# Gate map of one dense block built from one-hot rows on TensorE instead of by indirect writes

### What is the reference?

```python
def peer(x, w_q, sub_keys, u_emb, v_emb):
    ...
    eidx = jnp.take_along_axis(cidx, sel, axis=-1).reshape(N, PEER_HEADS * PEER_TOPK)
    gate = jax.nn.softmax(sc, axis=-1).reshape(N, PEER_HEADS * PEER_TOPK).astype(x.dtype)
    ...
    def block(args):
        xk, ek, gk = args
        a = jnp.einsum('nd,ned->ne', xk, u_emb[ek])
        coef = jax.nn.gelu(a, approximate=False) * gk
        return jnp.einsum('ne,ned->nd', coef, v_emb[ek])
```

### Which lines change?

Block 2 of the dense blocks (`HOT_BLOCKS = 1`) no longer uses indirect writes or `total_gate`. TensorE turns its picked keys `i1`, `i2` and its gates so that picks lie on partitions and frames in columns. For each frame DVE then makes a one-hot row of `i1` and one of `i2` for each of its 128 picks (bf16, 128 wide, 16 frames an instruction), multiplies the second by the gate, split in three bf16 parts, and TensorE multiplies the two: a 128x128 matrix of gates per frame, in 3 matmuls (384 for the block). This happens in 8 steps of 16 frames, one after every second up tile. ACT copies four banks of PSUM a step into a staging buffer (keys by 32 frames), and SyncE stores it into the gate map in 16 DMAs, one per up tile from the 8th on; each run of contiguous bytes in the map is 32 frames of 4 bytes. The 256 indirect writes of blocks 0 and 1, and their totals, are spread over 98 of the 104 up tiles instead of ten per tile, with four in flight. The zeros cover 256 frames instead of 384. The picked keys of all blocks are kept.

```diff
+HOT_BLOCKS = 1
+WRITTEN_BLOCKS = DENSE_BLOCKS - HOT_BLOCKS
+GATE_STEP, BANKROWS, PARTS, CHUNK_FRAMES, PIECES = 16, 4, 3, 32, 4
...
-                sp.dma_start(gates_d[:, rows], zeros[:].unsqueeze(1).broadcast_to([P, ZERO_ROWS, DENSE])).then_inc(zeroed, 16)
+                sp.dma_start(gates_d[:, rows, 0:WRITTEN], zeros[:].unsqueeze(1).broadcast_to([P, ZERO_ROWS, WRITTEN])).then_inc(zeroed, 16)
...
-    TOTALS = 10
-    IN_FLIGHT = 6
+    WRITES = WRITTEN_BLOCKS * SLOTS
+    LAST_TOTAL = TILES - 6
+    IN_FLIGHT = 4
...
+            def one_hots(n):
+
+                if n:
+                    dve.wait_ge(hot_done, n)
+                else:
+                    dve.wait_ge(spread, 2 + PARTS)
+                keys_b = gm.iota_b[:].rearrange("p (q t) -> p q t", t=2).unsqueeze(1).broadcast_to([P, STEP, PAIRS, 2])
+                nc.vector.tensor_tensor(pairs(gm.one2[:]), keys_b, token(gm.twice[:, 1], n), ALU.is_equal).then_inc(one2_done, 1)
+                if n >= 2:
+                    dve.wait_ge(mapped, (n - 1) * banks)
+                nc.vector.tensor_tensor(pairs(gm.one1[:, n % 2]), keys_b, token(gm.twice[:, 0], n),
+                                        ALU.is_equal).then_inc(one1_done, 1)
+
+            def gate_parts(n):
+
+                dve.wait_ge(one2_done, n + 1)
+                dve.wait_ge(one1_done, n + 1)
+                for x in range(PARTS):
+                    last = nc.vector.tensor_tensor(pairs(gm.val2[:, n % 2, x]), pairs(gm.one2[:]), token(gm.g_twice[:, x], n),
+                                                   ALU.mult)
+                last.then_inc(hot_done, 1)
...
             ut.split_lo(nc.vector, dve, R + 1)
+            dve.wait_ge(turned, 1)
+            split_gates()
+            spread_pairs()
             for n in range(TILES):
                 if n + 2 < TILES:
                     ut.split_lo(nc.vector, dve, n + (R + 2))
-                for m in range(n * TOTALS, min((n + 1) * TOTALS, DENSE_BLOCKS * SLOTS)):
+                if n < 2 * STEPS:
+                    if n % 2 == 0:
+                        one_hots(n // 2)
+                    else:
+                        gate_parts(n // 2)
+                for m in range(totals_by(n), totals_by(n + 1)):
                     total_gate(m, *place(m))
...
+            def rows(n, par, first):
+                pe.wait_ge(hot_done, n + 1)
+                for r in range(STEP):
+                    q, at = divmod(r, BANKROWS)
+                    if at == 0 and not first:
+                        pe.wait_ge(staged, n * banks - (banks - 1 - q))
+                    out = psum[:, q, at * P:(at + 1) * P]
+                    for x in range(PARTS):
+                        last = nc.tensor.matmul(out, gm.one1[:, par, r], gm.val2[:, par, x, r], start=x == 0,
+                                                stop=x == PARTS - 1)
+                    if at == BANKROWS - 1:
+                        last.then_inc(mapped, 1)
+
+            turn_picks()
+            for par in range(2):
+                ut.product(nc, pe, x_hi, x_lo, R + par, par, False)
+            for step in range(2):
+                for par in range(2):
+                    ut.product(nc, pe, x_hi, x_lo, R + 2 + 2 * step + par, par, False)
+                rows(step, step, step == 0)
+            with pe.Fori(1, STEPS // 2) as it:
+                for step in range(2):
+                    for par in range(2):
+                        ut.product(nc, pe, x_hi, x_lo, it * 4 + (R + 2 + 2 * step + par), par, False)
+                    rows(it * 2 + step, step, False)
...
+            def copy_rows(n):
+
+                ch, at = n // inner, n % inner * STEP
+                if n % inner == 0 and ch >= 2:
+                    act.wait_ge(gates_stored[ch % 2], 16 * PIECES * (ch // 2))
+                for q in range(banks):
+                    act.wait_ge(mapped, n * banks + q + 1)
+                    nc.scalar.activation(
+                        gm.stage[:, ch % 2, :, at + q * BANKROWS:at + (q + 1) * BANKROWS].rearrange("p i n -> p n i"),
+                        psum[:, q, :].rearrange("p (n i) -> p n i", i=NKEYS), ACT.Copy).then_inc(staged, 1)
...
+            def store_gates(k):
+
+                ch, x = divmod(k, PIECES)
+                if x == 0:
+                    sp.wait_ge(staged, (ch + 1) * inner * banks)
+                keys_x = slice(x * piece, (x + 1) * piece)
+                frames_x = slice(WRITTEN + ch * CHUNK_FRAMES, WRITTEN + (ch + 1) * CHUNK_FRAMES)
+                sp.dma_start(gates_d[keys_x, :, frames_x].rearrange("i p n -> p i n"),
+                             gm.stage[:, ch % 2, keys_x]).then_inc(gates_stored[ch % 2], 16)
...
                 ut.store(sp, acts_d, acts_s, R + n)
+                if FIRST_STORE <= n < FIRST_STORE + STORES:
+                    store_gates(n - FIRST_STORE)
```

More of the change, by code:

```diff
@@ L74 @@
 SLOTS = PEER_HEADS * PEER_TOPK
+HOT_BLOCKS = 1
+WRITTEN_BLOCKS = DENSE_BLOCKS - HOT_BLOCKS
+WRITTEN = WRITTEN_BLOCKS * P
+HOT = HOT_BLOCKS * P
+GATE_STEP, BANKROWS, PARTS, CHUNK_FRAMES, PIECES = 16, 4, 3, 32, 4
 ZERO_ROWS = 4
@@ L211, in program @@
                 places = dict(v_row=sb("v_row", [P, SLOTS], U32, c=c), act_at=sb("act_at", [P, SLOTS], U32, c=c),
-                              gate_at=sb("gate_at", [P, DENSE_BLOCKS, SLOTS], U32, c=c))
-                expert = sb("expert", [P, DENSE_BLOCKS, SLOTS], c=c)
+                              gate_at=sb("gate_at", [P, WRITTEN_BLOCKS, SLOTS], U32, c=c))
+                expert = sb("expert", [P, WRITTEN_BLOCKS, SLOTS], c=c)
+                keys = sb("picked_keys", [P, NB, 2, PEER_HEADS, PEER_TOPK], c=c)
                 gates = sb("gates", [P, NB, PEER_HEADS, PEER_TOPK], c=c)
@@ L219, in program @@
                     with ExitStack() as c4:
-                        route(c4, x_hi, x_lo, places, expert, gates, zeroed, wq, ut, **base)
+                        route(c4, x_hi, x_lo, places, expert, keys, gates, zeroed, wq, ut, **base)
                 high.close()
@@ L224, in program @@
                 with ExitStack() as c2:
+                    totals = GateTotals(c2, sb)
+                    with ExitStack() as c3:
+                        gm = GateTiles(c3, sb)
                     dn = DownTiles(c2, sb, sb_high)
-                    experts(c2, x_hi, x_lo, h2, places, expert, gates, zeroed, ut, dn, ss_final, rstd_final, g_final, g_final_in, **base)
+                    experts(c2, x_hi, x_lo, h2, places, expert, keys, gates, zeroed, ut, totals, gm, dn, ss_final, rstd_final, g_final, g_final_in, **base)
             nc.clear_and_free_semaphores(in_phase + lasting)
@@ L1493, in store, with route @@
         sp.dma_start(acts_s[n], self.out[:, i, DENSE:FRAMES]).then_inc(self.sparse_stored[i], 16)
-def route(c, x_hi, x_lo, places, expert, gates, zeroed, wq, ut, nc, io, sem, sb, psum, ident, iota, gates_d, acts_d, acts_s, **_):
+def route(c, x_hi, x_lo, places, expert, keys, gates, zeroed, wq, ut, nc, io, sem, sb, psum, ident, iota, gates_d, acts_d, acts_s, **_):
     G = 4
@@ L1533, in route @@
     halves = [sb(f"hit_half{w}", [P, 2 * PEER_HEADS * K, w], BF16, c=c) for w in (8, 4, 2)]
-    picked = sb("picked", [P, 2, 2, PEER_HEADS, K], c=c)
-    zeros = sb("zeros", [P, DENSE], c=c)
+    zeros = sb("zeros", [P, WRITTEN], c=c)
     gsum = sb("gate_sum", [P, NB, PEER_HEADS], c=c)
@@ L1770, in sums @@
                     whole = into[:]
-                nc.vector.tensor_tensor(picked[:, b % 2].rearrange("p t h k -> p (t h k)"), whole[:, :, 0], whole[:, :, 1],
+                nc.vector.tensor_tensor(keys[:, b].rearrange("p t h k -> p (t h k)"), whole[:, :, 0], whole[:, :, 1],
                                         ALU.add).then_inc(picked_done, 1)
@@ L1775, in addresses @@
             def addresses(b):
-                i1, i2 = (picked[:, b % 2, t].rearrange("p h k -> p (h k)") for t in range(2))
+                i1, i2 = (keys[:, b, t].rearrange("p h k -> p (h k)") for t in range(2))
                 if b >= DENSE_BLOCKS:
@@ L1780, in addresses @@
                                                    op0=ALU.mult, op1=ALU.add)
-                number = expert[:, b] if b < DENSE_BLOCKS else sparse_expert[:]
+                number = expert[:, b] if b < WRITTEN_BLOCKS else sparse_expert[:]
                 nc.vector.scalar_tensor_tensor(out=number, in0=i2, scalar=float(P), in1=i1,
                                                op0=ALU.mult, op1=ALU.add).then_inc(placed, 1)
-                dve.wait_ge(placed, b + 1)
-                if b < DENSE_BLOCKS:
+                dve.wait_ge(placed, min(b, WRITTEN_BLOCKS) + 1)
+                if b < WRITTEN_BLOCKS:
                     nc.vector.tensor_scalar(places["gate_at"][:, b], number, float(DENSE), frame[:, b:b + 1],
@@ L1828, in _ @@
                 sums(b)
+                if b < WRITTEN_BLOCKS:
+                    addresses(b)
                 if b + 1 < NB:
-                    addresses(b)
                     low_u(sel_up + SEL * b + 4)
```

(113 more changed lines are left out.)

### What does the profiler show before the change?

One profiled execution on the slowest core, in us unless ns is written; L12 is line 12 of the kernel. 1 busy time (PEld: TensorE's weight loads), 2 busy tenths in 40 slices (PEclk: granted clock), 3 DMA queues, 4 the chain that ended last, 5 costly groups with the idle time before them and its releaser, 6 DMA issues.

```text
span 1739.4 us, 23686 instructions
## 1 busy us (share of the span) xinstructions
PE 1703.9 (98%) x7926; PEld 1406.3 (81%) x7926; DVE 1109.9 (64%) x2997; ACT 576.3 (33%) x925; POOL 916.0 (53%) x828
## 2 busy tenths in 40 slices
PE   8999999999999999999999999999999999999997
PEld 6877877878888878888888888888888888888886
DVE  4249968544789877777522222224788888888886
ACT  4333225333322322222222222224333333333333
POOL 3644400002354007777777777771777777777710
PEclk9999999999999999999999999999999999999999
DMA  5322231115677645545547544544999999999991
GB/s 161 105 61 58 65 68 49 45 61 197 212 268 237 223 141 146 146 146 146 145 145 244 145 145 146 144 145 150 385 391 386 368 369 371 365 376 370 364 336 49
DMA packets 182675, 351.05 MB, mean 202 GB/s; under 512 B 35600, under 2 KB 118928, under 8 KB 182448
## 3 DMA queue, kind: packets, MB, share of 16 engines
q1 hardware_dynamic: 147776, 282.74, 49.2%
q0 software_dynamic: 34816, 67.41, 10.8%
HBM read 289.04 MB, written 61.02 MB: 201 GB/s over the span
## 4 chain that ended last, share of the span: by engine, by line
PE 63%; DVE 0%; issue 0%; DVEq 0%; ACT 0%
PE psum L398 21%; PE psum L400 21%; PE psum L399 21%; DVE mixed L2021 0%; DVE mixed L1998 0%; DVEq L1945 0%; DVE rstd_final L810 0%; DVE rstd_final L816 0%; DVE rstd_final L812 0%; DVE rstd_final L814 0%; DVE rstd_final L808 0%; ACT rstd_final L2132 0%; DVE rstd_final L2007 0%; DVE rstd_final L2005 0%
## 5 line engine op out<-in xcount | busy, mean ns | idle before, releaser
L2207 POOL DMA_INDIRECT gate_map<-gate_total,gate_at x384 | 405.2, 1055 | 200.9 <-issue 114.3
L398 PE MATMUL psum<-x_hi,ts_hi_u 128*128 128x512 f32 x1024 | 399.3, 390 | 4.0 <-PEq L1568 2.3
L399 PE MATMUL psum<-x_lo,ts_hi_u 128*128 128x512 f32 x1024 | 398.6, 389 | 0.0
L400 PE MATMUL psum<-x_hi,ts_lo_u 128*128 128x512 f32 x1024 | 398.5, 389 | 0.0
L1456 DVE TENSOR_TENSOR ts_lo_u<-ts_raw_u,ts_hi_u 128x1024 fp32r<-128x1024 f32 x116 | 142.2, 1226 | 339.5 <-ACT ts_hi_u L1451 336.8
L398 PE MATMUL psum<-v_hi,c_hi 128*128 128x512 f32 x768 | 298.8, 389 | 0.0
L400 PE MATMUL psum<-v_hi,c_lo 128*128 128x512 f32 x768 | 298.8, 389 | 0.0
L399 PE MATMUL psum<-v_lo,c_hi 128*128 128x512 f32 x768 | 298.8, 389 | 0.0
L1487 ACT ACTIVATE ut_out_u<-psum 128x512 f32<-128x512 f32 x128 | 76.6, 598 | 494.4 <-PE psum L400 494.4
L2112 ACT ACTIVATE v_hi<-v_raw 128x1024 fp32r<-128x1024 f32 x128 | 135.9, 1061 | 312.9 <-PE psum L400 312.9
L398 PEld LDWEIGHTS psum<-x_hi,ts_hi_u 128*128 128x128 f32 x1024 | 192.2, 188 | 44.7 <-issue 2.7
(11 more groups left out here) (242 smaller groups left out, 2328.1 us busy)
## 6 DMA issues: line engine op xcount, KB each, us to landing
ts_raw_u<-in_peer_u SPq DMA_DIRECT2D x128, 512.0 KB
v_raw<-in_peer_v SPq DMA_DIRECT2D x128, 512.0 KB, 6.1
gate_map<-zeros SPq DMA_DIRECT2D x32, 768.0 KB, 6.6
up_acts<-ut_out_u SPq DMA_DIRECT2D x128, 192.0 KB, 1.9
act_in<-up_acts SPq DMA_DIRECT2D x128, 192.0 KB, 6.5
gate_in<-gate_map SPq DMA_DIRECT2D x128, 192.0 KB, 7.1
raw_in<-in_w_in SPq DMA_DIRECT2D x56, 256.0 KB, 2.8
ts_raw_wq<-in_peer_wq SPq DMA_DIRECT2D x16, 512.0 KB, 6.3
```

The lines of the kernel that those rows point to most:

```text
L398: nc.tensor.matmul(out, l_hi, r_hi, start=first, stop=False)
L399: nc.tensor.matmul(out, l_hi, r_lo, start=False, stop=False)
L400: return nc.tensor.matmul(out, l_lo, r_hi, start=False, stop=last)
L2207: nc.gpsimd.indirect_dma_start(gate_cells, bass.IndirectOffsetOnAxis(places["gate_at"][:, b, j:j + 1], 0), dn.total[:, b, j:j + 1], None). ...
```

### How long did it take before?

| what | before |
|---|---|
| median of 3 runs | 1742.22 us (1741.97 to 1742.33) |
| profiled execution: time, span | 1741.25 us, 1739.4 us |
| granted TensorE clock, share of full speed | 0.998 |
| PE busy, share of the span | 1703.9 us, 98% |
| DVE busy | 1109.9 us, 64% |
| ACT busy | 576.3 us, 33% |
| POOL (GpSimd) busy | 916.0 us, 53% |
| instructions | 23686 |

### Faster or slower?

Slower: a run takes 1.3% more time than it did.

The kernel after takes 1764.44 us (median of 6 runs, 1763.0 to 1767.4) beside 1742.1 us before (6 runs, 1741.82 to 1744.4). The ratio is 1.0127, 95% interval [1.0114, 1.014]: 22.3 us slower. The profiled execution has a span of 1762.4 us (1739.4 us before), both at a granted clock of 0.998.

What follows compares the result with a forecast made beforehand. TensorE, busy throughout the up stage, was taken as the bound: the removal gives 0, the 384 added matmuls 25 us, turns and small gaps some 3 us, so 28 us slower at 1770 us, between 1763 and 1808 (slower 95%).

Steps and rivals of the forecast that it cites:

- The removed 128 indirect writes and 128 totals: Up stage, GpSimd writes (about 1.06 us each) and DVE totals (0.35 us each): no tile waits for them, so removal gives 0.
- The rival: Up stage: indirect-write traffic slows up matmuls; with a third gone, 2500 gain over 10 ns each, ending at 1740 us; faster 2%.
- 384 matmuls at 0.065 us, 25 us: TensorE, up stage: added 128-column bf16 matmuls, between 0.057 us by columns (22 us) and 0.13 us from fp32 (50 us).
- 3 us for turns and gaps: TensorE, up stage: the turns and small gaps add some 3 us beside the new matmuls.
- DVE and ACT have room: Up stage: DVE's added 6.1 us per two tiles stays under 10.9 us plus matmuls of a step; ACT's four copies delay nothing.
- The risk that 65536 runs of 128 bytes overload DMA: Map stores, up stage: above some 15 to 25 ns of an engine per run, up tiles come late, giving 1800 us and more.

### Why was the prediction right?

The forecast was 1770 us (1763 to 1808), slower, by 28 us; measured were 1764.44 us beside 1742.1 us, 22.3 us, near the lower end of the range. The main cause: TensorE sets the time of the whole stage without a gap, and the change puts 384 more matmuls on it. Added by themselves to the kernel before, on tiles of zeros and with nothing else of the change, they took it to 1765.49 us, the whole slowdown.

- *The removed 128 indirect writes and 128 totals are off the path, worth 0.* Right. With the removal alone the kernel took 1742.27 us, ratio 1.0001 [0.9992, 1.0011]. GpSimd lost 62.5 us of work and DVE 73.9 us in a stretch of 200 us, and TensorE did 443 matmuls per 100 us as before.
- *The rival, that the traffic of indirect writes slows the up matmuls and less of it makes the kernel faster.* It fell by the same kernel, which did not gain.
- *384 matmuls at 0.065 us, 25 us.* Right in kind, the size too high. In the trace 48 of them take 2.66 us, 55.4 ns each, 21.3 us in all. That is the figure that the prediction drew from the columns alone (0.057 us, 22 us); the other, 0.13 us from fp32 matmuls of the same width, was no guide, and its choice of 0.065 us between the two was a guess on the high side. With 64 columns instead of 128 and the same weight loads the kernel took 1754.58 us, and one matmul 29.4 ns: nearly all of the cost goes with the moving columns.
  The Trainium skill, "TensorE: Matmul & The Clock Gate", section "Back-to-back issue gap", gives about 56 ns for an isolated matmul of 128 columns and about 81 ns in a stream of weight loads and matmuls; by 81 ns the 384 would cost 31.1 us, an estimate from that page. The trace has a weight load before each matmul and shows 55.4 ns, so the first figure fits here and the second does not.
- *3 us for turns and gaps.* Too high: 0.16 us a step behind the 48 matmuls, 8 x 0.16 = 1.3 us, and 0.28 us for the turns (three transposes on TensorE, 640.00 to 640.28 us in the trace). Together 22.9 us, beside 22.3 us measured. Both terms of the sum erred upwards; the forecast did not come close by errors that cancel.
- *DVE and ACT have room.* Right: TensorE had no wait for either after the start of the stage.
- *The risk that 65536 runs of 128 bytes overload DMA.* It did not strike, but it was closer than the sum suggests. While the map was stored the DMA share was 0.89 to 1.04, beside 0.48 with the map left out; the DMA engines were full at the end. The cost of a run follows from the kernel with the 384 matmuls alone, whose up tiles come at the same pace: over 650 to 850 us its share was 0.44, that of the kernel after 0.75, so a run costs about 0.31 x 200 us x 16 engines / 65536 = 15 ns of an engine, an estimate (a little more, as that kernel makes more indirect writes). That is the lower edge of the 15 to 25 ns named as the limit, for which the prediction gives no working.
  The traces bear out why it just held. An up tile's own traffic takes 0.48 x 5.43 = 2.6 us of all 16 engines, the 4096 runs of one store 4096 x 15 ns / 16 = 3.8 us, 6.4 us together (an estimate). A tile took 6.84 us on average in the steps of the kernel after, and nothing waited. With 64 columns it took 6.2 us, and ACT waited 2.7 us for a staging buffer, TensorE not at all. When nearly all the new matmuls were taken out it took 5.6 us: ACT waited 8.5 us, 5.5 us of them at once, TensorE 2.3 us for a split (the low part of an up tile's weights), and the kernel took 1747.42 us. The matmuls themselves gave the stores their time.

### What carries over to other kernels?

Where one engine is busy 100.00 of 100 us in the stage that the change touches, work taken off the other engines was worth nothing, however large its row, and work put on that engine cost its full pace: count instructions times the spacing of their starts, not times their mean duration, which counts the overlap twice. Price a short bf16 matmul by its moving columns (here 0.43 ns a column at 128, 0.46 ns at 64). Check as well what the new work hides: a store that fits beside a slow step may not fit once the step is made faster.

### What did the runs show of the hardware that was not expected?

- A bf16 matmul of 64 columns with its own load of 128 weight columns takes 29.4 ns in a row of 48, though each load is listed at 98 ns; at this pace the loads overlap and do not hold it up.
- After a row of bf16 matmuls the first two split-fp32 matmuls start 0.31 us apart instead of 0.226; it is so after 48 matmuls of 128 or 64 columns alike. What causes it was not tried.
- The 16 stores of the map took only 0.45 to 0.50 us each to issue. The cost shows in the load behind them on the same queue. SyncE in the kernel after, in the order of time:
```profile
720.13 0.48 SPq L2331 DMA_DIRECT2D gate_map<-gate_stage  x1
720.66 4.40 SPq L1454 DMA_DIRECT2D ts_raw_u<-in_peer_u  x1
```
  The issue of an up load takes 4.40 us there; in the kernel before the longest of all 128 took 1.3 us and the median 0.45 us. The Trainium skill, "DMA: Bandwidth & Descriptors", section "Why small descriptors are slow (HBM only)", names a fixed overhead per packet for small descriptors. The estimate of 15 ns for a run of 128 bytes agrees in kind, since 128 bytes at the 371 GB/s that this kernel moves over 16 engines in its down stage would take 128 / 23.2 = 5.5 ns. What part of the difference is that overhead, no run here shows.
